# Stick-breaking suffix sums as two single-pass products over a rounded part and its rest, and one activation table set for exponential and logarithm

## The chip, the core and the metric

The kernel runs on one core of a Trainium2 chip. The metric is the device time of one execution in microseconds; lower is better. The core has a matrix engine (PE, which reads its weights from a weight loader, PEld), a vector engine (DVE), an activation engine (ACT), GpSimd (POOL) and a queue that issues transfers (SP). All five run their own instruction streams in order and meet only at semaphores.

## What is computed

The reference is one layer of a decoder: 512 new prompt tokens and 8 decode tokens go through three gated branches (a short convolution, stick-breaking attention, cross-attention to a memory), are merged, and go through a mixture of 32 experts. The change lies in the stick-breaking attention of the prompt, eight heads of width 64:

```python
z = einsum('bqhd,bkhd->bhqk', q, k) * (SB_HEAD_DIM ** -0.5) + sb_bias
causal = k_pos[None, :] < q_pos[:, None]
log_keep = where(causal, log_sigmoid(-z), 0.0)
log_a = log_sigmoid(z) + cumsum(log_keep, axis=3, reverse=True) - log_keep
a = where(causal, exp(log_a), 0.0)
out = einsum('bhqk,bkhd->bqhd', a, v)
```

With softplus sp = -log_keep, the exponent of a weight is z minus the sum of sp over this key and all later keys. That sum over keys is what the text calls the suffix sum.

## The kernel before

The merge of the three branches runs in three phases of eight steps. A step makes one chunk of 128 channels of a branch's gate (`three_pass`, 48 products, line 718) and of its output (`branch`, 24 products, line 848); DVE multiplies both (line 1696) and adds them to the total (line 1698). To keep the precision of fp32 with the fast single-pass type (F32R), every operand is split there into a rounded part (`hi`, an ACT copy) and its rest (`lo`, a DVE subtraction), and hi·hi, lo·hi and hi·lo are summed.

In the second phase each step also carries one head of the stick-breaking attention. Keys lie on the partitions, queries along the free axis, and only the causal part of four key blocks is kept: 512, 384, 256 and 128 columns, 1280 in all. On PE a step of head h runs in this order: gate of the step; in heads 2, 4 and 6 the weighted values of the two heads before (`values`, line 999); the scores of head h+1 (`scores`, line 960); the suffix sums of head h (`suffix_sums`, lines 974 and 979); in heads 2 to 5 the values of two decode tokens (`two_values`, line 898), in heads 6 and 7 four transposes; the branch product. The suffix sums are plain fp32 products of the softplus tile `sp_sb` with a triangle (`tri_from`) inside a key block and with `ones` for the later blocks: ten products per head with 2560 columns, done for key block 0, 1, 3 and then 2. The sums of block 2 stand in the same bank as scores of head h+1, so ahead of them PE waits until ACT has read those scores (`z_read`).

ACT, in order, per step: split of the next gate weights (line 1254) and branch weights (1315), sigmoid of the gate (1310), in heads 2, 4 and 6 a copy of the values (1394), then `front` of head h+1, which reads the scores twice (scaled with bias, line 1378; absolute value, line 1380, which signals `z_read`), takes the exponential (1383) and the logarithm of one plus it (1384); last the weights of head h (exponential, line 1390), for which it waits until POOL has masked `z_sb`. The functions sit in different activation table sets, and a load (ACT_TABLE_LOAD) stands wherever the next function is not in the current set: ahead of the sigmoid, the first exponential, the logarithm and the second exponential.

DVE, in order, per step: the rests of the branch weights (1729) and gate weights (1540), the subtraction of the suffix sums from `z_sb` (1818, 1820), the merge (1696, 1698), the softplus of head h+1 (1797). POOL masks (line 386) the softplus of head h+1 and then the scores of head h, and issues gathers of cached values.

Of the kernel before, what the change touches and what calls it, by code (L numbers as in the profile page):

```python
# [14 lines left out]
F32 = mybir.dt.float32  # L15
F32R = mybir.dt.float32r
I32 = mybir.dt.int32
ALU = mybir.AluOpType
ACT = mybir.ActivationFunctionType
AX = mybir.AxisListType  # L20

P = 128
D = 1024
SEQ = 512
# [45 lines left out]
SCORE_AT = (0, 512, 1024, 896)  # L70
SCORE_N = 1280

SUM_AT = (1536, 2048, 1280, 2432)


def build(nc, io):
    ctx = ExitStack()
    with ctx:
        start = -(-nc.sbuf_base // 64) * 64
# [6 lines left out]
        def place(name, region, offset, shape, dt=F32):  # L86
            return nc.alloc_sbuf_tensor_at(name, [P] + list(shape), dt, offset=at[region] + offset)
# [12 lines left out]
        def sem(name):  # L100
            return ctx.enter_context(nc.semaphore(name))
# [4 lines left out]
        tri_from = misc("tri_from", [P])  # L106
        tri_before = misc("tri_before", [P])
        ones = misc("ones", [P])
# [82 lines left out]
        y_lo = place("y_lo", "ys", 0, [3 * CW, TOK], F32R)  # L191
        w_br_lo = place("w_br_lo", "t", 53632, [RING, CW, P], F32R)
        sp_sb = place("sp_sb", "t", 18432, [2, SCORE_N])
        gate_sb = place("gate_sb", "t", 32768, [2, TOK])
        merged = place("merged", "t", 36992, [KD, TOK])
        qx_hi = place("qx_hi", "t", 36992 + 4 * 4 * TOK, [W], F32R)
# [12 lines left out]
        prob = place("prob", "ys", C0 * chunk, [2, 2, NM])  # L209
        prob_t = place("prob_t", "qk", (V0 - FIRST) * chunk, [2, SEQ])  # L210
        a_sb = place("a_sb", "qk", 0, [2, SCORE_N])


        w1_sb = [place("w1_a", "t", 0, [KD, DE]), place("w1_b", "ws", 16384, [KD, DE]), place("w1_c", "xn", 0, [KD, DE])]
# [83 lines left out]
        acc_all = ctx.enter_context(nc.psum_tensor("acc_all", [P, 8 * 512], F32))  # L298
# [13 lines left out]
        def tok(tt):  # L312
# [23 lines left out]
            "cs_ps", "cs_mx", "cs_exp", "cs_nrm", "ct_ps", "ct_sb", "cy_ps", "cy_sb"))  # L336
        z_ps, z_read, ln_ok, sp_ok, sp_cut, s_ps, t_ok, t_cut, a_ok, y_ps, y_sb = (sem(n) for n in (
            "z_ps", "z_read", "ln_ok", "sp_ok", "sp_cut", "s_ps", "t_ok", "t_cut", "a_ok", "y_ps", "y_sb"))
        zs_ok, zsln_ok, zssp_ok, ss_ps, ts_ok, as_ok = (sem(n) for n in (
            "zs_ok", "zsln_ok", "zssp_ok", "ss_ps", "ts_ok", "as_ok"))  # L340
        zm_ps, zm_mx, pm_exp, pm_ok, pmt_ps, pmt_sb = (sem(n) for n in (
# [353 lines left out]
        def _(pe):  # L695
# [5 lines left out]
            for k in range(KD):  # L701
                mm = turn(cols(2, 384 + k * NB, NB), x_in[0:NB, NT - 1, k * P:(k + 1) * P], NB)
# [3 lines left out]
            for tt in range(NT - 1):  # L706
                pe.wait_ge(xn_ok, tt + 2)
                for k in range(4):
                    mm = turn(bank(4 + k)[:, tok(tt)], x_in[:, tt, k * P:(k + 1) * P], P)
# [20 lines left out]
            for k in range(KD):  # L730
                pe.wait_ge(xt_lo, k + 2)
                if k + 4 < KD:
                    for tt in range(NT - 1):
                        mm = turn(bank(4 + k)[:, tok(tt)], x_in[:, tt, (k + 4) * P:(k + 5) * P], P)
# [3 lines left out]
                mm = three_products(1, k, acc_pair(2))  # L738
# [45 lines left out]
            for m in range(PART1, IN_CHUNKS):  # L784
                project(m, m % RING)
                if m == 16:
# [3 lines left out]
                    for tt in range(NT):  # L790
                        for h in range(XH):
                            mm = pe.matmul(out[0:rows(tt), tt * XH + h:tt * XH + h + 1], qx_sq[:, h, tok(tt)],
                                           ones[:, 0:1], start=True, stop=True)
# [5 lines left out]
                elif m == 19:  # L799
# [5 lines left out]
                    for q in range(2 * CW):  # L805
                        mm = turn(out[:, q * NB:(q + 1) * NB], state[0:NB, q * P:(q + 1) * P], NB)
# [16 lines left out]
                elif m == 27:  # L823
# [3 lines left out]
                    for c in range(CW):  # L827
                        mm = turn(out[0:2 + NB, c * P:(c + 1) * P], proj[:, C0 + c, SEQ - 2:TOK], P)
# [135 lines left out]

            def suffix_sums(h):

                pe.wait_ge(sp_cut, 4 * (h + 1))
                if h >= 1:
                    pe.wait_ge(t_ok, h)

                for kb in (0, 1, 3, 2):
                    if kb == 2 and h + 1 < HEADS:
                        pe.wait_ge(z_read, h + 2)
                    mm = pe.matmul(acc_all[:, SUM_AT[kb]:SUM_AT[kb] + SEQ - kb * P], tri_from[:, :],  # L974
                                   sp_sb[:, h % 2, SCORE_AT[kb]:SCORE_AT[kb] + SEQ - kb * P], start=True, stop=(kb == 3),
                                   skip_group_check=True)
                    for later in range(kb + 1, 4):
                        off = (later - kb) * P
                        mm = pe.matmul(acc_all[:, SUM_AT[kb] + off:SUM_AT[kb] + SEQ - kb * P], ones[:, :],  # L979
                                       sp_sb[:, h % 2, SCORE_AT[later]:SCORE_AT[later] + SEQ - later * P],  # L980
                                       start=False, stop=(later == 3), skip_group_check=True)
                mm.then_inc(s_ps, 1)

            def values(pair):
# [230 lines left out]
        def _(act):  # L1215
# [96 lines left out]
            def split_branch(n, slot, group, loads):  # L1312

                act.wait_ge(br_ld[slot], loads)
                act.activation(w_br_hi[group][:, :, :], w_br[:, slot, :, :], ACT.Copy).then_inc(wb_hi, 1)
# [53 lines left out]

            def front(h):  # L1370

                act.wait_ge(z_ps, h + 1)
                if h >= 2:
                    act.wait_ge(a_ok, h - 1)
                    act.wait_ge(s_ps, h - 1)
                else:
                    act.wait_ge(dot_ok, 2 * NB)
                act.activation(z_sb[:, h % 2, :], acc_all[:, 0:SCORE_N], ACT.Identity, bias=sbias_bc[:, h:h + 1],
                               scale=SB_SCALE)
                act.activation(sp_sb[:, h % 2, :], acc_all[:, 0:SCORE_N], ACT.Abs, bias=sbias_bc[:, h:h + 1],  # L1380
                               scale=SB_SCALE).then_inc(z_read, 1)
                act.wait_ge(z_read, h + 1)
                link(act.activation(sp_sb[:, h % 2, :], sp_sb[:, h % 2, :], ACT.Exp, scale=-1.0))
                act.activation(sp_sb[:, h % 2, :], sp_sb[:, h % 2, :], ACT.Ln, bias=1.0).then_inc(ln_ok, 1)

            def weights(h):
                act.wait_ge(t_cut, 4 * (h + 1))
# [17 lines left out]
            split_branch(KD, 0, 1, 16 * (KD // RING + 1))  # L1405
            split_chunk(IN_CHUNKS + KD + 2)

            act.wait_ge(zs_ok, 1)
            link(act.activation(z_abs[:, :, :, :], zs[:, :, :, :], ACT.Abs))
            link(act.activation(z_abs[:, :, :, :], z_abs[:, :, :, :], ACT.Exp, scale=-1.0))  # L1410
            act.activation(z_abs[:, :, :, :], z_abs[:, :, :, :], ACT.Ln, bias=1.0).then_inc(zsln_ok, 1)
            for h in range(HEADS):
                n = KD + h
                if h >= 1:
                    split_chunk(IN_CHUNKS + n + 2)
                    act.wait_ge(br_ps, n)
                    split_branch(n, n % RING, 1, 16 * (n // RING + 1))
                if h == 1:
                    act.wait_ge(ts_ok, 1)
                    act.activation(a_s[:, :, :, 0:HEADS].rearrange("p j b h -> p (j b) h"),  # L1420
                                   zs[:, :, :, :].rearrange("p j b h -> p (j b) h"), ACT.Exp).then_inc(as_ok, 1)
                sigmoid(n, 6)
                if h >= 2 and h % 2 == 0:
                    stick_out(h // 2 - 1)
                if h + 1 < HEADS:
                    front(h + 1)
                weights(h)
# [83 lines left out]
        def _(dve):  # L1511
# [31 lines left out]
            def rest_chunk(m):  # L1543
                rest(m % RING, m)
# [264 lines left out]
            for h in range(HEADS):  # L1809
                n = KD + h  # L1810
                if h == 0:
                    rest_inputs(1, y_hi_x)
                rest_branch(n, n % RING, 1)
                rest_chunk(IN_CHUNKS + n + 2)

                dve.wait_ge(s_ps, h + 1)
                low, cut_at = SUM_AT[2], SCORE_AT[2]
                dve.tensor_tensor(z_sb[:, h % 2, 0:cut_at], z_sb[:, h % 2, 0:cut_at],
                                  acc_all[:, SUM_AT[0]:SUM_AT[0] + cut_at], ALU.subtract)
                dve.tensor_tensor(z_sb[:, h % 2, cut_at:SCORE_N], z_sb[:, h % 2, cut_at:SCORE_N],  # L1820
                                  acc_all[:, low:low + SCORE_N - cut_at], ALU.subtract).then_inc(t_ok, 1)
                if 2 <= h < 6:
                    two_out(1, 2 * (h - 2))
                elif h >= 6:

                    g = h - 6
                    dve.wait_ge(yt_ps, 3 + g)
                    turned = bank(5).rearrange("p (c s x) -> p c s x", c=CW, s=PER)
                    for c in range(CW):
                        for r in range(2):  # L1830
                            pr = slice(r * HD, (r + 1) * HD)
                            last = dve.tensor_copy(proj[pr, C0 + c, SEQ + PER * g:SEQ + PER * (g + 1)],
                                                   turned[pr, c, :, 2 * c + r])
                    last.then_inc(yt_sb, 1)
                merge(n, merged[:, h, :], acc_pair(6))
                if h + 1 < HEADS:
                    softplus(h + 1)
                if h == 0:
                    dve.wait_ge(ss_ps, 1)
                    per = NB * HEADS  # L1840
                    zs_flat = zs[:, :, :, :].rearrange("p j b h -> p j (b h)")
                    dve.tensor_tensor(zs_flat, zs_flat, cols(5, SUMS_AT, 2 * per).rearrange("p (j n) -> p j n", j=2),
                                      ALU.subtract).then_inc(ts_ok, 1)
# [224 lines left out]
```

## Time and profile before

| | us |
|---|---|
| median of 3 runs | 1253.45 |
| lowest and highest run | 1250.24, 1257.55 |
| span of the profiled execution | 1251.9 |
| PE busy in it | 1072.1 (86%) |
| DVE, ACT, POOL busy | 364.5, 313.5, 104.3 |

The profile is of one execution; the time of that execution outside its span is not given, so the span stands beside the median of the runs. Times in it are counted from the first instruction. Busy times are by engine and overlap; the matrix engine's clock has two levels, 1.2 and 2.4 GHz, shown as a granted clock of 0.50 and 1.00.

### The profile page before, as it was taken

How to read it: one execution, taken by the hardware profiler on the slowest of the kernel's cores; microseconds unless marked ns; L12 is line 12 of the kernel's file. 1: busy time of each engine (PE TensorE's matmuls, PEld its weight loads, DVE VectorE, ACT ScalarE, POOL GpSimd, SP SyncE). 2: the span in 40 equal slices, each digit the busy share in tenths (PEclk: the TensorE clock that was granted, in tenths of full speed). 3: DMA queues.
4: the chain of work that ended last, by engine and by line, in shares of the span. 5: the costliest groups of instructions: out<-in, count | busy, mean ns of one | idle time of the engine just before them, and what ended most of it. 6: DMA issues, size and time to landing. Idle time of an engine off the chain costs nothing.

```text
span 1251.9 us, 15084 instructions
## 1 busy us (share of the span) xinstructions
PE 1072.1 (86%) x6031; PEld 682.9 (55%) x6031; DVE 364.5 (29%) x582; ACT 313.5 (25%) x419; POOL 104.3 (8%) x201
## 2 busy tenths in 40 slices
PE   6999999999999999999965888888888888888880
PEld 5999968887677677994542333333333333333330
DVE  4222336867443334332233111111111111111114
ACT  5323202555386766321120000000101000101000
POOL 0000000022012320000001000000000000000003
PEclk9999999999999999999986988889988889988885
DMA  5624314454311322644065999999999999999605
GB/s 173 236 101 169 122 64 166 136 205 152 135 43 68 93 84 75 255 159 172 35 277 189 381 404 399 401 397 392 400 408 402 397 392 398 399 407 401 256 15 213
DMA packets 56688, 299.53 MB, mean 239 GB/s; under 512 B 7706, under 2 KB 7978, under 8 KB 36100
## 3 DMA queue, kind: packets, MB, share of 16 engines
q1 hardware_dynamic: 41236, 258.94, 52.9%
q0 software_dynamic: 7520, 25.24, 6.5%
q10 hardware_dynamic: 7888, 14.72, 3.5%
q8 instruction: 32, 0.52, 0.2%
q14 instruction: 12, 0.10, 0.0%
HBM read 283.01 MB, written 20.06 MB: 242 GB/s over the span
## 4 chain that ended last, share of the span: by engine, by line
PE 83%; DVE 7%; issue 5%; DMA 3%; ACT 1%; POOL 1%; SPq 0%; POOLq 0%; ACTq 0%; DVEq 0%
PE acc_all L718 24%; PE acc_all L1179 18%; PE acc_all L1194 13%; PE acc_all L697 6%; PE acc_all L848 5%; PE acc_all L1096 4%; PE acc_all L779 2%; DVE xg_t L1987 2%; DVE up_sb L1989 2%; PE acc_all L974 1%; PE acc_all L979 1%; PE acc_all L960 1%; PE acc_all L898 1%; DMA vals<-in_cache_mem_v 1%; PE acc_all L999 1%
## 5 line engine op out<-in xcount | busy, mean ns | idle before, releaser
L718 PE MATMUL acc_all<-xn_hi,w_hi 128*128 128x260 f32 x832 | 173.6, 290 | 10.7 <-DVE gate_sb L1696 6.0
L718 PE MATMUL acc_all<-xn_hi,w_lo 128*128 128x260 f32 x832 | 168.3, 284 | 0.0
L718 PE MATMUL acc_all<-xn_lo,w_hi 128*128 128x260 f32 x832 | 168.0, 284 | 0.0
L718 PEld LDWEIGHTS acc_all<-xn_hi,w_hi 128*128 128x128 f32 x832 | 129.5, 190 | 18.6 <-issue 17.1
L718 PEld LDWEIGHTS acc_all<-xn_lo,w_hi 128*128 128x128 f32 x832 | 129.2, 190 | 0.0
L718 PEld LDWEIGHTS acc_all<-xn_hi,w_lo 128*128 128x128 f32 x832 | 129.0, 190 | 0.0
L1489 ACT ACTIVATE gate_h<-acc_all 128x256 f32<-128x256 f32 x32 | 12.3, 384 | 315.9 <-PE acc_all L697 315.9
L1989 DVE COPY up_sb<-acc_all 128x512 f32<-128x512 f32 x32 | 22.1, 690 | 232.9 <-PE acc_all L1180 232.9
L1179 PE MATMUL acc_all<-w_a,xg_t 128*64 128x512 f32 x176 | 80.5, 612 | 8.7 <-DVE xg_t L1987 8.7
L1179 PE MATMUL acc_all<-w_b,xg_t 128*64 128x512 f32 x176 | 77.9, 595 | 8.7 <-DVE xg_t L1987 8.7
L1540 DVE TENSOR_TENSOR w_lo<-w_raw,w_hi 128x1024 fp32r<-128x1024 f32 x52 | 63.4, 1221 | 64.1 <-ACT w_hi L1254 63.9
L1987 DVE COPY xg_t<-acc_all 128x512 f32<-128x512 f32 x32 | 22.1, 692 | 203.1 <-PE acc_all L697 203.1
L1180 PE MATMUL acc_all<-w_a,xg_t 128*64 128x512 f32 x176 | 80.6, 612 | 0.0
L1180 PE MATMUL acc_all<-w_b,xg_t 128*64 128x512 f32 x176 | 77.9, 595 | 0.0
L1179 PE MATMUL acc_all<-w_c,xg_t 128*64 128x512 f32 x160 | 70.8, 595 | 7.8 <-DVE xg_t L1987 7.8
L1180 PE MATMUL acc_all<-w_c,xg_t 128*64 128x512 f32 x160 | 70.8, 595 | 0.0
L1194 PE MATMUL acc_all<-w_b,act_t 128*64 128x512 f32 x88 | 56.9, 806 | 15.7 <-issue 15.7
L1194 PE MATMUL acc_all<-w_a,act_t 128*64 128x512 f32 x88 | 56.8, 805 | 15.7 <-issue 15.7
L1492 ACT ACTIVATE y_out<-acc_all 128x512 f32<-128x512 f32 x32 | 19.1, 597 | 200.2 <-PE acc_all L1196 200.2
L1194 PE MATMUL acc_all<-w_c,act_t 128*64 128x512 f32 x80 | 51.8, 807 | 14.3 <-issue 14.3
L1196 PE MATMUL acc_all<-w_b,act_t 128*64 128x512 f32 x88 | 57.0, 807 | 0.0
L1196 PE MATMUL acc_all<-w_a,act_t 128*64 128x512 f32 x88 | 57.0, 807 | 0.0
(344 smaller groups left out, 1663.8 us busy)
## 6 DMA issues: line engine op xcount, KB each, us to landing
w_a<-in_w SPq DMA_DIRECT2D x44, 1024.0 KB, 9.9
w_b<-in_w SPq DMA_DIRECT2D x44, 1024.0 KB, 10.1
w_c<-in_w SPq DMA_DIRECT2D x40, 1024.0 KB, 9.9
w_raw<-in_w_in SPq DMA_DIRECT2D x52, 512.0 KB, 3.5
w_a<-in_w SPq DMA_DIRECT2D x11, 2048.0 KB, 11.6
w_b<-in_w SPq DMA_DIRECT2D x11, 2048.0 KB, 11.6
w_c<-in_w SPq DMA_DIRECT2D x10, 2048.0 KB, 11.8
y_dram<-y_out ACTq DMA_DIRECT2D x64, 128.0 KB, 8.6
```

Of the source, the lines that this page charges most:

```text
L697: return pe.transpose(out, in_, ident[0:k, 0:k])
L718: mm = pe.matmul(out[:, a, :], w[:, slot, k, :], x[:, k, a * HALF_TOK:(a + 1) * HALF_TOK], start=first, stop=last)
L779: mm = pe.matmul(out, mem_t[:, k, mt * P:(mt + 1) * P], w_mem[:, k, half * W:(half + 1) * W], start=(k == 0), stop=(k == KD - 1))
L848: mm = pe.matmul(out[:, a, :], w, x[:, a * HALF_TOK:(a + 1) * HALF_TOK], start=begin, stop=end)
L1096: mm = pe.matmul(bank(n % 4), merged[:, k, tok(tt)], w_o[:, k, half * 512:(half + 1) * 512], start=(k == 0), stop=(k == KD - 1))
L1179: pe.matmul(bank(5)[0:CAP, :], xg_t[:, slot, k, :], w1_sb[w][:, k, :], start=(k == 0), stop=(k == KD - 1))
L1180: mm = pe.matmul(bank(5)[CAP:P, :], xg_t[:, slot, k, :], w3_sb[w][:, k, :], start=(k == 0), stop=(k == KD - 1))
L1194: pe.matmul(bank(7)[0:CAP, :], act_t[:, slot, c, :], w2_sb[w][:, c, 0:DE], start=(c == 0), stop=(c == CW - 1))
L1196: mm = pe.matmul(bank(7)[CAP:P, :], act_t[:, slot, c, :], w2_sb[w][:, c, DE:D], start=(c == 0), stop=(c == CW - 1))
L1540: dve.tensor_tensor(w_lo[:, slot, :, :], w_raw[:, slot, :, :], w_hi[:, slot, :, :].bitcast(F32), ALU.subtract).then_inc(split_lo, 1)
L1987: dve.tensor_copy(xg_t[:, slot, :, :], bank(4).rearrange("p (k t) -> p k t", k=KD)).then_inc(xgt_sb, 1)
L1989: dve.tensor_copy(up_sb[:, slot, :], bank(5)).then_inc(up_ok, 1)
```

## The change

The suffix sums are taken over two F32R tiles: `sp_hi`, the rounded softplus, and `sp_lo`, what the rounding left, which replaces the softplus in its own place. Each of the ten products of a head becomes two. ACT makes `sp_hi` in a new step `split_sums`, DVE makes `sp_lo`, and PE waits for that. The triangle and the ones are copied to F32R once. `front` now begins with an explicit load of a table set that holds both exponential and logarithm.

```diff
@@ suffix_sums(h), PE
-                pe.wait_ge(sp_cut, 4 * (h + 1))
+                pe.wait_ge(sp_lo_ok, h + 1)
                 if h >= 1:
                     pe.wait_ge(t_ok, h)
                 for kb in (0, 1, 3, 2):
                     if kb == 2 and h + 1 < HEADS:
                         pe.wait_ge(z_read, h + 2)
-                    mm = pe.matmul(acc_all[...], tri_from[:, :], sp_sb[...], start=True, stop=(kb == 3), ...)
+                    for sp, hi in ((sp_hi[:, :], True), (sp_lo[:, h % 2, :], False)):
+                        mm = pe.matmul(acc_all[...], tri_r[:, :], sp[...], start=hi, stop=(kb == 3 and not hi), ...)
                     for later in range(kb + 1, 4):
-                        mm = pe.matmul(acc_all[...], ones[:, :], sp_sb[...], start=False, ...)
+                        for sp, hi in ((sp_hi[:, :], True), (sp_lo[:, h % 2, :], False)):
+                            mm = pe.matmul(acc_all[...], ones_r[:, :], sp[...], start=False, ...)
@@ front(h), ACT
+                act.preload_act_table_set("natural_log_exp_and_others")
                 act.wait_ge(z_ps, h + 1)
@@ ACT, new
+            def split_sums(h):
+                act.wait_ge(sp_cut, 4 * (h + 1))
+                if h >= 1:
+                    act.wait_ge(s_ps, h)
+                act.activation(sp_hi[:, :], sp_sb[:, h % 2, :], ACT.Copy).then_inc(sp_hi_ok, 1)
@@ ACT, once before head 0
+            act.activation(tri_r[:, :], tri_from[:, :], ACT.Copy)
+            act.activation(ones_r[:, :], ones[:, :], ACT.Copy)
@@ ACT, step of head h
                     split_branch(n, n % RING, 1, 16 * (n // RING + 1))
+                split_sums(h)
                 if h == 1:
                     act.wait_ge(ts_ok, 1)
                     act.activation(a_s[...], zs[...], ACT.Exp).then_inc(as_ok, 1)
                 sigmoid(n, 6)
@@ DVE, step of head h
                 rest_chunk(IN_CHUNKS + n + 2)
+                dve.wait_ge(sp_hi_ok, h + 1)
+                dve.tensor_tensor(sp_lo[:, h % 2, :], sp_sb[:, h % 2, :], sp_hi[:, :].bitcast(F32), ALU.subtract
+                                  ).then_inc(sp_lo_ok, 1)
                 dve.wait_ge(s_ps, h + 1)
```

## Rows read from the trace of the kernel before

**Rows 1.** The page: span, and the chain that ended last by engine.
```profile
span 1251.9 us, 15084 instructions
...
PE 83%; DVE 7%; issue 5%; DMA 3%; ACT 1%; POOL 1%; SPq 0%; POOLq 0%; ACTq 0%; DVEq 0%
```

**Rows 2.** Chain of waits, head 3: start, length, engine, line, count.
```profile
400.69 0.71 DVE gate_sb L1696
...
401.53 6.00 PE acc_all L718 x48
407.53 2.35 PE acc_all L960 x8
409.88 1.05 PE acc_all L974 x2
...
414.41 1.84 PE acc_all L898 x8
...
419.43 0.71 DVE gate_sb L1696
```

**Rows 3.** Timeline of ACT, head 3: start, length, line, tiles, idle before.
```profile
405.62 1.28 ACT L1390 ACTIVATE a_sb<-z_sb 128x1280 f32<-128x1280 f32 x1 [5.42 <-POOL z_sb L386]
406.80 1.04 ACT L1254 ACTIVATE w_hi<-w_raw 128x1024 fp32r<-128x1024 f32 x1
407.75 0.61 ACT L1315 ACTIVATE w_br_hi_x<-w_br 128x512 fp32r<-128x512 f32 x1
408.38 1.28 ACT L1310 ACT_TABLE_LOAD   x1
409.67 0.60 ACT L1310 ACTIVATE gate_sb<-acc_all 128x520 f32<-128x520 f32 x1
410.17 1.32 ACT L1378 ACTIVATE z_sb<-acc_all,sbias_bc 128x1280 f32<-128x1280 f32 x1
411.38 1.33 ACT L1380 ACTIVATE sp_sb<-acc_all,sbias_bc 128x1280 f32<-128x1280 f32 x1
```

**Rows 4.** Timeline of DVE, head 3.
```profile
402.03 1.48 DVE L1797 SCALAR_TENSOR_TENSOR sp_sb<-z_sb,sp_sb 128x1280 f32<-128x1280 f32 x1
...
409.00 1.22 DVE L1540 TENSOR_TENSOR w_lo<-w_raw,w_hi 128x1024 fp32r<-128x1024 f32 x1
```

**Rows 5.** Chain of waits: head 1's merge start, then where sums end, heads 1 and 4.
```profile
362.97 0.71 DVE gate_sb L1696
...
376.66 2.89 PE acc_all L848 x24
...
435.46 1.84 PE acc_all L898 x8
```

**Rows 6.** Chain of waits: end of sums in head 0, sums of head 7.
```profile
359.99 2.89 PE acc_all L848 x24
...
485.44 0.86 PE acc_all L974 x2
...
489.82 1.22 DVE z_sb L1818
```

**Rows 7.** Timeline of DVE: last rest of weights in heads 0 and 7.
```profile
356.90 1.22 DVE L1540 TENSOR_TENSOR w_lo<-w_raw,w_hi 128x1024 fp32r<-128x1024 f32 x1
...
486.92 1.22 DVE L1540 TENSOR_TENSOR w_lo<-w_raw,w_hi 128x1024 fp32r<-128x1024 f32 x1
```

**Rows 8.** Timeline of ACT: decode softplus ahead of head 0, second load.
```profile
352.22 1.28 ACT L1411 ACT_TABLE_LOAD   x1
```

**Rows 9.** Windows: length, busy by engine (instructions), granted clock, DMA share, GB/s.
```profile
401.53:420.27 18.74, 17.79 (x109) 13.80 (x109) 6.87 (x9) 13.46 (x12) 6.39 (x12) 1.00 0.32 99
...
338.70:345.50 6.80, 6.10 (x16) 3.22 (x14) 0.37 (x4) 5.99 (x6) 0.00 (x0) 0.52 0.01 2
905.50:908.70 3.20, 1.00 (x6) 0.57 (x5) 1.53 (x3) 0.38 (x1) 0.00 (x0) 0.96 1.02 373
908.70:911.90 3.20, 3.18 (x8) 1.10 (x10) 0.00 (x0) 0.00 (x0) 0.00 (x0) 0.50 1.02 430
```

More of the change, by code:

```diff
@@ L193, in build @@
         sp_sb = place("sp_sb", "t", 18432, [2, SCORE_N])
+        sp_lo = place("sp_lo", "t", 18432, [2, SCORE_N], F32R)
         gate_sb = place("gate_sb", "t", 32768, [2, TOK])
@@ L211, in build @@
         a_sb = place("a_sb", "qk", 0, [2, SCORE_N])
+        sp_hi = place("sp_hi", "qk", 10240, [SCORE_N], F32R)
+        tri_r = place("tri_r", "qk", 15360, [P], F32R)
+        ones_r = place("ones_r", "qk", 15872, [P], F32R)
         w1_sb = [place("w1_a", "t", 0, [KD, DE]), place("w1_b", "ws", 16384, [KD, DE]), place("w1_c", "xn", 0, [KD, DE])]
@@ L338, in build @@
             "z_ps", "z_read", "ln_ok", "sp_ok", "sp_cut", "s_ps", "t_ok", "t_cut", "a_ok", "y_ps", "y_sb"))
+        sp_hi_ok, sp_lo_ok = sem("sp_hi_ok"), sem("sp_lo_ok")
         zs_ok, zsln_ok, zssp_ok, ss_ps, ts_ok, as_ok = (sem(n) for n in (
@@ L973, in suffix_sums @@
                         pe.wait_ge(z_read, h + 2)
-                    mm = pe.matmul(acc_all[:, SUM_AT[kb]:SUM_AT[kb] + SEQ - kb * P], tri_from[:, :],
-                                   sp_sb[:, h % 2, SCORE_AT[kb]:SCORE_AT[kb] + SEQ - kb * P], start=True, stop=(kb == 3),
-                                   skip_group_check=True)
+                    for sp, hi in ((sp_hi[:, :], True), (sp_lo[:, h % 2, :], False)):
+                        mm = pe.matmul(acc_all[:, SUM_AT[kb]:SUM_AT[kb] + SEQ - kb * P], tri_r[:, :],
+                                       sp[:, SCORE_AT[kb]:SCORE_AT[kb] + SEQ - kb * P], start=hi, stop=(kb == 3 and not hi),
+                                       skip_group_check=True)
                     for later in range(kb + 1, 4):
                         off = (later - kb) * P
-                        mm = pe.matmul(acc_all[:, SUM_AT[kb] + off:SUM_AT[kb] + SEQ - kb * P], ones[:, :],
-                                       sp_sb[:, h % 2, SCORE_AT[later]:SCORE_AT[later] + SEQ - later * P],
-                                       start=False, stop=(later == 3), skip_group_check=True)
+                        for sp, hi in ((sp_hi[:, :], True), (sp_lo[:, h % 2, :], False)):
+                            mm = pe.matmul(acc_all[:, SUM_AT[kb] + off:SUM_AT[kb] + SEQ - kb * P], ones_r[:, :],
+                                           sp[:, SCORE_AT[later]:SCORE_AT[later] + SEQ - later * P],
+                                           start=False, stop=(later == 3 and not hi), skip_group_check=True)
                 mm.then_inc(s_ps, 1)
```

## The prediction

> **What bounds the kernel now.** First the page's chain: PE holds 83% of it, over a span of 1251.9 us [rows 1]. The change touches only the second phase, the eight head steps, so the next view is the chain inside one such step. In head 3 it never leaves PE but for the merge: gate products from 401.53, scores of the next head from 407.53, suffix sums from 409.88, two decode tokens' values from 414.41 and the branch after them, and the next merge at 419.43 [rows 2]. PE is busy for 17.79 of 18.74 us at a granted clock of 1.00, which is 2.4 GHz; ACT for 13.46, DVE for 6.87 [rows 9]. So the sums, 414.41 - 409.88 = 4.53 us, lie on the path in full, and a shorter sum is worth its whole saving as long as PE stays the bound. The last view is then the timelines of ACT and DVE, to see whether the new operands can be there in time. They can't.
>
> I count from the start of a step's merge on DVE (400.69 for head 3). All of the chain below hangs on it: softplus, POOL's masks, then ACT's weights at 405.62, for which ACT had idled 5.42 us [rows 2, 3]. In that frame the sums begin at 9.19 and end at 13.72.
>
> **The products.** Ten fp32 products with 2560 columns become twenty single-pass ones with 5120. 48 single-pass products of 260 columns take 6.00 us, 125 ns each, 0.48 ns a column [rows 2]: 5120 x 0.48 = 2.46 us. The trace shows no single-pass product narrower than 260. Eight of the twenty have 128 columns: 62 ns each by the column rate, 125 if they cost what a 260-wide one does. I take the middle, 94 ns, so 2.46 + 8 x 0.032 = 2.7 us, with 2.5 and 3.0 as nearby bounds. The far bound prices every piece of 128 or 256 columns at today's rate, 4.53/2560 = 1.77 ns a column: 2560 such columns make 4.53, the other 2560 make 1.23, in all 5.8 us. I stay by the 260-wide row, as 256 columns are nearest to it. PE thus saves 1.8 us a head, 15 us over eight. Of the 2.7 us, key block 2, behind `z_read`, has 768 columns: 768 x 0.48 + 2 x 0.032 = 0.43 us (0.37 to 1.36). The other blocks take 2.3.
>
> **The new operands.** ACT's copy to `sp_hi` has 1280 elements. An SBUF activation of this size took 1.28 us [rows 3]. It stands behind the branch-weight split, which ends at 408.36, 7.67 in the frame; neighbours overlap by 0.09 [rows 3], so it runs from 7.58 to 8.86. Its input was masked long before (POOL masks it ahead of what released the weights). The subtraction on DVE is priced by the softplus, same size, 1.48 us [rows 4]. It is queued behind the rest of the gate weights, which ends at 410.22, 9.53 in the frame [rows 4]: from 9.45 to 10.93. From DVE's end to PE's first product the chain shows 401.53 - 401.40 = 0.13 us [rows 2]; the sums begin at 11.07 instead of 9.19, PE idles 1.9 us, and the first three blocks end near 13.4. Alone that would be covered by the shorter sums. Behind DVE's new wait stands only the subtraction of the sums, which can't run earlier.
>
> **The table loads.** Gone are the load for the logarithm and that for the weights' exponential; the load for the first exponential moves. The two that go lie beside other work: after them ACT waits 5.42 us for POOL [rows 3]. They are worth nothing. The moved one costs. It stood between the score reads and the exponential; now it stands ahead of the reads. On ACT after the copy (8.86): load 1.28 to 10.16, sigmoid 0.60 to 10.78, load 1.28 to 12.08, first read, the second 1.21 later, and its 1.33 us end at 14.64 (20 ns between a load and its neighbours, as now [rows 3]). Before, the reads ended at 412.71, 12.02 in the frame, ahead of block 2. Now PE waits for them: block 2 from 14.77 to 15.20, against a sum that ended at 13.72. What follows on PE is unchanged, so head 3 is 1.5 us longer. The path is now merge, softplus, masks, weights, two splits, copy, two loads, sigmoid, two reads.
>
> A rule of the Trainium skill would put the load higher. ScalarE: Activation LUTs, "What ACT_TABLE_LOAD costs", gives a switch 1283 ns and a drain of about 1380 ns. The trace has the first number and not the second: sigmoid starts 0.01 us after its load ends [rows 3]. By that rule the new load would cost 1.4 us more in heads 1 to 6, and the sum below would be some 8 us higher.
>
> **The sum.** Where the sums end, new less old, gives each step's change, as all behind is the same.
> - Heads 3 and 5: +1.5 each.
> - Head 1 has no decode values ahead of its branch, and its sums ended at 376.66 - 362.97 = 13.69 [rows 5]. A small exponential on ACT (0.2) stands behind the copy: 15.4, +1.7.
> - Heads 2, 4 and 6 have 2.3 us of values ahead of the scores, so the sums ended at 435.46 - 419.43 = 16.03 in head 4 [rows 2, 5], the others alike. ACT has the copy of the values more, 0.61 less the overlap [rows 3]: 15.20 + 0.52 = 15.72, -0.3 each. PE's 1.8 us saved go to waiting for the reads.
> - Head 7 makes no scores and waits for no reads. Its gate weights' rest ends at 488.14 [rows 7]; less 0.08, plus 1.48 and 0.13, sums start at 489.69 where they started at 485.44 [rows 6]. With 2.7 they end 492.4, against 489.8: +2.6. All that follows (subtraction, masks, weights, values) is on the chain.
> - Head 0: two loads go from the decode softplus ahead of it [rows 8], two small copies come (0.2 each after overlap) and the chain ahead moves by 0.1, so DVE reaches its last rest 2.1 earlier, done at 358.12 - 2.1 = 356.0 [rows 7]. Rest of the softplus to 357.5, sums from 357.6 to 360.3 against 359.99 [rows 6]: +0.3.
>
> In all 0.3 + 1.7 + 3.0 - 0.9 + 2.6 = +6.7 us. Third phase and experts hang on PE's end and shift with it; no transfer is moved.
>
> **PE's clock.** After a stretch from 905.5 with 1.00 us of work in 3.2, the clock fell to 0.50, 1.2 GHz, and the next 3.2 us of dense products did half their work [rows 9]: 1.6 us lost. Head 7 now has 4.2 us without any product before its sums, so I add 1.6 there. In heads 0, 1, 3 and 5 the gap is 1.9 us, behind the scores; I add nothing for them, as sums at half speed would still mostly end before the reads. Forecast: 1251.9 + 6.7 + 1.6 = 1260.2 on the span, and with the 1.5 us between this span and the runs' median 1262.
>
> **The rivals.**
> 1. *The clock falls in every step.* A longer fall, 6.8 us at 0.52, stands from 338.7 [rows 9]. If each of the eight steps loses 1.6 us, it is 6 to 7 x 1.6 = 10 more: 1272. Against it: in heads 2, 4 and 6 the gap is only some 1.3 us between dense work. TensorE: Matmul & The Clock Gate of the Trainium skill ("Why this matters for your kernels") also warns of idle gaps between bursts; the rows agree. Narrow products at the far bound end in the same place (heads 1 to 6 about 1.5 to 2 each).
> 2. *The moved load costs twice.* If a pause as long as the load itself (1.28 us) comes with it, since it now stands ahead of a wait and of a read of PE's sums, heads 1 to 6 lose 7.7 us more: 1270. The loads seen have no such pause [rows 3]. This is the drain of the Trainium skill's ScalarE: Activation LUTs.
> 3. *The load doesn't stand ahead of the reads* (it is placed at the first exponential, as now). Reads end at 13.36; block 2 is done by 13.9 in heads 3 and 5 (+0.2), 14.1 in head 1 (+0.4), 14.4 in heads 2, 4, 6 (-1.6). With heads 0 and 7 it is -1.1, with the clock +0.5: 1254, no change. It decides from the reads' end: no later than 13.4 in the frame. For it: loads are put at the first user today. Against it: the diff writes this one out.
> 4. *PE stays the bound.* Copy and subtraction are hidden and block 2 doesn't wait: 8 x 1.8 = 15 less, 1239. Against it stand the 11.07 and 14.64 above, made of rows.
>
> **How the numbers follow.** The forecast has 0.58, rivals 1 to 4 have 0.17, 0.04, 0.13, 0.08. Within the forecast a quarter falls under 1259.7, which is 0.5% over the median and about what a measurement can tell from no change. Slower: 0.43 + 0.17 + 0.04 = 0.64; same: 0.15 + 0.13 = 0.28; faster: 0.08. The range goes from rival 3 to rival 1, 1252 to 1273, and leaves out rival 4 and the tails. The forecast's own is 1257 to 1267.
>
> **What would show it.** In the trace after: two ACT loads a step, not four, one ahead of the first read of the scores; sums of head 3 starting about 11.1 after the merge, block 2 about 14.8; head 2 and 4 steps about 20.7 long, 3 and 5 about 20.2; a 4 us gap in head 7, with 0.50 behind it. The prediction is wrong if PE has no wait ahead of block 2, if the sums take over 3 us, or if the clock falls in most steps.

## The result and the profile after

The changed kernel takes 1265.38 us (median; 1264.49 to 1268.87) against 1253.57: a ratio of 1.0101, 95% interval 1.0072 to 1.0129. It is slower, as forecast, by 11.8 us where 8.3 were worked out; 1265.4 lies in the range. The interval is 9.0 to 16.2 us, and the 8.3 lie just under it.

The page of the profile after, its span, its busy row and its chain by engine (compare [rows 1]):

```profile
span 1262.6 us, 15093 instructions
...
PE 1066.0 (84%) x6031; PEld 687.9 (54%) x6031; DVE 376.1 (30%) x590; ACT 303.2 (24%) x413; POOL 104.3 (8%) x201
...
PE 71%; issue 14%; DVE 6%; POOL 3%; DMA 3%; ACT 1%; POOLq 0%; SPq 0%; ACTq 0%; DVEq 0%
```

PE and ACT are busy for less time than before (1072.1 and 313.5 us), and the span is 10.7 us longer. PE's share of the chain falls from 83% to 71%; "issue", time in which an engine waited for nothing that the profile shows, rises from 5% to 14% [rows 1].

ACT in head 3, kernel after (start, length, line; answers to [rows 3]):

```profile
411.52 1.27 ACT L1405 ACTIVATE a_sb<-z_sb 128x1280 f32<-128x1280 f32 x1 [8.42 <-POOL z_sb L391]
...
413.65 0.61 ACT L1322 ACTIVATE w_br_hi_x<-w_br 128x512 fp32r<-128x512 f32 x1
414.17 1.25 ACT L1399 ACTIVATE sp_hi<-sp_sb 128x1280 fp32r<-128x1280 f32 x1
415.44 1.28 ACT L1317 ACT_TABLE_LOAD   x1
416.73 0.60 ACT L1317 ACTIVATE gate_sb<-acc_all 128x520 f32<-128x520 f32 x1
417.36 1.28 ACT L1379 ACT_TABLE_LOAD   x1
418.65 1.33 ACT L1386 ACTIVATE z_sb<-acc_all,sbias_bc 128x1280 f32<-128x1280 f32 x1
419.88 1.32 ACT L1388 ACTIVATE sp_sb<-acc_all,sbias_bc 128x1280 f32<-128x1280 f32 x1
```

DVE in heads 3 and 4, kernel after: the merge that starts head 3's frame, the rest of the softplus, the next merge.

```profile
406.58 0.70 DVE L1715 TENSOR_TENSOR gate_sb<-gate_sb,acc_all 128x520 f32<-128x520 f32 x1 [2.79 <-PE acc_all L853]
...
416.04 1.49 DVE L1835 TENSOR_TENSOR sp_lo<-sp_sb,sp_hi 128x1280 fp32r<-128x1280 f32 x1
...
427.13 0.70 DVE L1715 TENSOR_TENSOR gate_sb<-gate_sb,acc_all 128x520 f32<-128x520 f32 x1 [2.43 <-PE acc_all L853]
```

PE, kernel after: the first product of block 2 in head 2, the first of the sums in head 3, the first of block 2 in head 3, the first of the sums in head 7; in brackets how long PE had been idle and what released it.

```profile
400.55 0.39 PE L980 MATMUL acc_all<-sp_hi,tri_r 128*128 128x256 f32 x1 [1.22 <-ACT sp_sb L1388]
...
417.58 0.50 PE L980 MATMUL acc_all<-sp_hi,tri_r 128*128 128x512 f32 x1 [1.80 <-DVE sp_lo L1835]
...
421.40 0.43 PE L980 MATMUL acc_all<-sp_hi,tri_r 128*128 128x256 f32 x1
...
498.76 0.79 PE L980 MATMUL acc_all<-sp_hi,tri_r 128*128 128x512 f32 x1 [4.19 <-DVE sp_lo L1835]
```

The reader sees the path of the prediction in rows. Counted from the merge at 406.58, the copy ends at 8.84, the second load at 12.06 and the reads at 14.62. PE idles for DVE's rest 1.80 us ahead of the sums of head 3 and 4.19 us ahead of those of head 7, and for the reads 1.22 us ahead of block 2 in head 2 (line 1388 signals `z_read`). In head 3 PE has no wait ahead of block 2: its sums run at half speed and come to it at 421.40, 0.2 us after the reads end (421.20), so there the late operands and the reads end together. ACT waits for POOL in front of the weights for 8.42 us where it waited 5.42 [rows 3]; most of the 3.0 us more is the two loads of 1.28 us that are saved.

Where the time went can be read off the starts of the merges' first instruction on DVE (line 1696 before, 1715 after). A step of head h goes from one to the next; head 0's is counted from the last merge of the first phase (334.41 and 335.26).

```
step of head        0      1      2      3      4      5      6      7    sum
before          28.56  16.68  21.04  18.74  21.04  18.74  19.39  14.59  158.78
after           29.64  20.49  21.19  20.55  20.82  20.56  19.26  19.56  172.07
difference       1.08   3.81   0.15   1.81  -0.22   1.82  -0.13   4.97   13.29
```

The first phase ends 0.85 us later in this execution, the steps add 13.3, and 3.4 come back after them; 0.85 + 13.3 - 3.4 is the 10.7 between the spans. What comes back can't be put down to the change: from the last merge of this phase to the end the eleven profiles of this text take 755.3 to 758.7 us, and the two compared here happen to be the shortest (after) and the longest (before). It lies mostly in the first expert, where the clock rises earlier in the execution after than in that before. Windows of 6.5 us from the first expert's start, before and then after (length, busy by engine, granted clock third from the end):

```profile
674.30:680.80 6.50, 6.49 (x18) 1.99 (x20) 0.00 (x0) 0.00 (x0) 0.92 (x1) 0.58 0.25 75
```

```profile
688.50:695.00 6.50, 6.49 (x24) 2.09 (x26) 0.00 (x0) 0.00 (x0) 0.92 (x1) 0.79 0.32 90
```

A part of what the steps add is PE's clock. Windows of the kernel after: heads 1 to 7, the falls in heads 0, 1 and 3, head 7's sums.

```profile
365.00:512.00 147.00, 124.94 (x803) 104.11 (x803) 59.69 (x79) 84.41 (x80) 32.01 (x76) 0.93 0.22 71
346.50:353.40 6.90, 5.72 (x26) 5.75 (x27) 2.63 (x3) 6.72 (x11) 1.03 (x4) 0.51 0.00 0
377.20:384.10 6.90, 6.47 (x31) 6.29 (x30) 1.55 (x2) 5.06 (x4) 0.00 (x0) 0.51 0.01 2
418.30:421.60 3.30, 3.30 (x16) 3.30 (x15) 0.00 (x0) 3.26 (x4) 0.00 (x0) 0.50 0.10 40
498.76:503.93 5.17, 5.17 (x22) 4.98 (x23) 0.00 (x0) 1.06 (x1) 0.00 (x0) 0.54 0.00 0
```

Head 3 before ran at 1.00 throughout [rows 9]. Now the clock is at 0.50, 1.2 GHz, in part of heads 1, 3, 5 and 7, each time in or just behind a pause of PE ahead of the sums. Head 0 had a fall before too [rows 9].

### The profile page after: what moved, and what is told of

It is laid out like the page before. It is cut to its first block, busy times and chain, and to the rows that moved or that the text cites. A ratio compares the mean times of both kernels' runs of the same rounds, so it can differ in the third digit from the quotient of the medians.

```text
span 1262.6 us, 15093 instructions
## 1 busy us (share of the span) xinstructions
PE 1066.0 (84%) x6031; PEld 687.9 (54%) x6031; DVE 376.1 (30%) x590; ACT 303.2 (24%) x413; POOL 104.3 (8%) x201
## 4 chain that ended last, share of the span: by engine, by line
PE 71%; issue 14%; DVE 6%; POOL 3%; DMA 3%; ACT 1%; POOLq 0%; SPq 0%; ACTq 0%; DVEq 0%
PE acc_all L723 20%; PE acc_all L1186 18%; PE acc_all L1201 13%; PE acc_all L702 6%; PE acc_all L1103 4%; PE acc_all L853 3%; PE acc_all L784 2%; DVE up_sb L2011 2%; DVE xg_t L2009 2%; POOL vals L606 1%; DMA vals<-in_cache_mem_v 1%; DMA x_in<-in_x_prompt 1%; DMA yb<-y_dram,dest_i 1%; POOL z_sb L391 1%; PE acc_all L903 1%
## 5 line engine op out<-in xcount | busy, mean ns | idle before, releaser
L723 PEld LDWEIGHTS acc_all<-xn_hi,w_lo 128*128 128x128 f32 x832 | 130.2, 191 | 0.0
L1186 PE MATMUL acc_all<-w_a,xg_t 128*64 128x512 f32 x176 | 79.2, 603 | 8.7 <-DVE xg_t L2009 8.7
L1187 PE MATMUL acc_all<-w_a,xg_t 128*64 128x512 f32 x176 | 79.2, 604 | 0.0
L1201 PE MATMUL acc_all<-w_a,act_t 128*64 128x512 f32 x88 | 55.3, 787 | 15.7 <-issue 15.7
L1261 ACT ACTIVATE w_hi<-w_raw 128x1024 fp32r<-128x1024 f32 x52 | 54.4, 1048 | 6.7 <-DMA w_raw<-in_w_in 6.4
```

Of the source, the lines that this page charges most:

```text
L723: mm = pe.matmul(out[:, a, :], w[:, slot, k, :], x[:, k, a * HALF_TOK:(a + 1) * HALF_TOK], start=first, stop=last)
L1186: pe.matmul(bank(5)[0:CAP, :], xg_t[:, slot, k, :], w1_sb[w][:, k, :], start=(k == 0), stop=(k == KD - 1))
L1187: mm = pe.matmul(bank(5)[CAP:P, :], xg_t[:, slot, k, :], w3_sb[w][:, k, :], start=(k == 0), stop=(k == KD - 1))
L1201: pe.matmul(bank(7)[0:CAP, :], act_t[:, slot, c, :], w2_sb[w][:, c, 0:DE], start=(c == 0), stop=(c == CW - 1))
L1261: act.activation(w_hi[:, slot, :, :], w_raw[:, slot, :, :], ACT.Copy).then_inc(split_hi, 1)
```

## The experiments

**The load behind the reads.** In `front`, only the explicit load moves:

```diff
-                act.preload_act_table_set("natural_log_exp_and_others")
                 act.wait_ge(z_ps, h + 1)
                 ...                       # two reads of the scores
                 act.wait_ge(z_read, h + 1)
+                act.preload_act_table_set("natural_log_exp_and_others")
                 link(act.activation(sp_sb[...], sp_sb[...], ACT.Exp, scale=-1.0))
```

> The explicit load of the set with exponential and logarithm stands behind the two reads of the scores instead of ahead of them; all else as in the changed kernel (1265.4 us). Theory, the reads end 1.29 us later for it and block 2 of the sums waits for them: reads end about 13.4 us after the merge's start instead of 14.6, heads 1 to 6 shorten by some 1.2 each, about 1258. Rival, the late operands (copy and rest) set the end: no change, 1265. Rival, the falls of the clock are the whole loss: about 1265 as the gap ahead of the sums stays.

Measured 1260.25 us, ratio to the kernel before 1.0052 (1.0033 to 1.0071): 5 us better, 7 were expected. ACT in head 3, whose merge starts at 405.43:

```profile
415.59 0.60 ACT L1317 ACTIVATE gate_sb<-acc_all 128x520 f32<-128x520 f32 x1
416.09 1.32 ACT L1385 ACTIVATE z_sb<-acc_all,sbias_bc 128x1280 f32<-128x1280 f32 x1
417.30 1.33 ACT L1387 ACTIVATE sp_sb<-acc_all,sbias_bc 128x1280 f32<-128x1280 f32 x1
418.65 1.28 ACT L1389 ACT_TABLE_LOAD   x1
```

The reads end at 13.20 instead of 14.62, and heads 2, 4 and 6 shorten by 1.0 each as expected (20.18, 19.82, 18.24). Heads 3 and 5 stay at 20.55: there the sums themselves now end late, since the clock falls in them as well (0.50 from 417 to 420). So the load's place is a part of the loss, 3 us over heads 2, 4 and 6, and the late operands, by way of the clock, another. Heads 1 and 7 are shorter as well in this profile (18.55 and 18.86 against 20.49 and 19.56): the falls of the clock in them last 3.4 us instead of 6.8. Whether that is the load's doing isn't shown; head 7 makes no scores and has no such load.

**The sums without the shared set.** The explicit load is deleted; the loads stand as before the change.

> The new sums with the activation tables as before the change: no explicit load, loads at the first exponential, the logarithm and the weights. Theory, the loads that the change saves lie beside other work, so this equals the kernel with the load behind the reads: 1258, within 2 us of it. Rival, the saved loads are worth their 1.28 us each: some 2 us a head more than that kernel, 1270 and over.

Measured 1262.02 us, ratio 1.0062 (1.0040 to 1.0084), against 1260.25 with the set behind the reads. The intervals overlap, so the 1.8 us between the two aren't clear of the noise, and the rival's 2 us a head is out. In the profiles heads 2 to 6 last the same to 0.02 us (20.18, 20.53, 19.82, 20.58, 18.24 here): there the saved loads are worth nothing. Heads 1 and 7 are 1.1 and 1.4 us longer here (19.69, 20.30); the clock's falls in them last 6.8 us, against 3.4.

**The shared set without the sums.** The kernel before with the explicit load at the start of `front`.

> The kernel before with the explicit load at the start of the front and nothing else of the change. Theory: reads of the scores end at 13.3 us after the merge's start instead of 12.0, PE comes to block 2 at 13.2, so heads 1, 3 and 5 lose 0.2 or so each and the others nothing: 1254 to 1255, no change against 1253.6. Rival, the load ahead of the reads costs by itself: 1.3 us in each of seven heads, 1262.

Measured 1256.81 us, ratio 1.0017 (1.0000 to 1.0034). Against 1254.58 for the kernel before beside it that is 2.2 us, at the edge of the noise. Steps of heads 2, 4 and 6 are unchanged to 0.05 (21.05, 21.05, 19.44); those of heads 1, 3 and 5 are 0.9, 0.7 and 0.7 longer (17.59, 19.41, 19.42), not 0.2. PE in head 3, merge at 404.10:

```profile
416.76 0.39 PE L974 MATMUL acc_all<-sp_sb,tri_from 128*128 128x128 f32 x2
417.60 0.70 PE L974 MATMUL acc_all<-sp_sb,tri_from 128*128 128x256 f32 x2 [0.45 <-ACT sp_sb L1381]
```

The load ahead of the reads alone makes PE wait 0.45 us ahead of block 2. So it is not free even by itself. In heads 2, 4 and 6 it costs nothing here and 1.0 us each once the copy stands ahead of it, as the first experiment shows.

**The rounded part alone.** The sums take `sp_hi` only: ten products, and PE waits for ACT's copy instead of DVE's rest. The rest's part of the sums is left out.

> The sums leave out the rest: ten products of the rounded part, PE waits for the ACT copy instead of DVE's rest; the rest is still computed and not used. Theory, heads 1 to 6 wait for the reads of the scores all the same, so the step from merge to merge stays within 0.5 us of the changed kernel's wherever the clock stays up; head 7 starts its sums 2.1 us earlier and halves them, head 0 gains 1 or so: about 1259. Rival, the late rest and the doubled products are the loss: 2 us or more in every head, 1247.

Measured 1265.82 us, ratio 1.0098 (1.0067 to 1.0128): as slow as with all twenty products. PE in head 3 (merge at 404.26), block 2, and the windows from there:

```profile
418.92 0.58 PE L980 MATMUL acc_all<-sp_hi,tri_r 128*128 128x256 f32 x1 [4.19 <-ACT sp_sb L1388]
```

```profile
417.50:424.30 6.80, 5.38 (x16) 2.26 (x17) 2.25 (x3) 3.91 (x4) 0.00 (x0) 0.51 0.00 0
424.30:437.00 12.70, 11.75 (x88) 9.71 (x87) 5.26 (x6) 5.21 (x6) 6.21 (x12) 1.00 0.41 119
```

With half the products and no wait for DVE, block 2 starts at 14.66, where it started at 14.82 with all of them, and DVE reads the sums at 15.38 instead of 15.58. So the reads alone are enough to set the end in heads 1 to 6, without the rest and with half the products. The second half of the expectation failed: the time did not fall to 1259. PE now idles 4.19 us ahead of block 2, its clock falls to 0.51 for 6.8 us and takes the decode values and the start of the branch with it; heads 2 to 5 last 22.6, 22.6, 23.4 and 21.8. Head 7 did shorten, from 19.56 to 14.12.

**PE kept busy in its pauses.** Products whose result is overwritten, into the places of the next results:

```diff
                 if h >= 1:
                     pe.wait_ge(t_ok, h)
+                    keep_busy((0, 12, 0, 12, 0, 12, 0, 30)[h], acc_all[:, SUM_AT[0]:SUM_AT[0] + HALF_TOK])
+                pe.wait_ge(sp_lo_ok, h + 1)
                 ...
                     if kb == 2 and h + 1 < HEADS:
+                        if h >= 1:
+                            pe.wait_ge(gt_sb, KD + h + 1)
+                            keep_busy(8, bank(6)[:, 0:HALF_TOK])
                         pe.wait_ge(z_read, h + 2)
```

> The changed kernel with products that nobody reads put where PE waits: ahead of the sums 12 of 260 columns in heads 1, 3 and 5 and 30 in head 7 (1.4 and 3.6 us), ahead of block 2 eight (1 us) in heads 1 to 6; they go to PSUM places that are overwritten next. If the clock's falls in the steps cost what I read (head 1 2.1 us, heads 3 and 5 0.3 each, head 7 2.4): the granted clock stays at 1.00 through heads 1 to 7 and the time falls by 4 to 5, 1260 to 1261, still slower than before. Rival, the clock is the whole loss: 1254 or less. Rival, the clock costs nothing here: 1265 to 1267.

Measured 1261.09 us, ratio 1.0055 (1.0034 to 1.0075). Heads 1 to 7 in one window, then the first product of head 7's sums and the first behind them:

```profile
365.00:510.00 145.00, 134.38 (x938) 112.75 (x938) 61.04 (x80) 87.04 (x82) 32.00 (x76) 1.00 0.25 78
```

```profile
496.31 0.50 PE L989 MATMUL acc_all<-sp_hi,tri_r 128*128 128x512 f32 x1 [0.57 <-DVE sp_lo L1844]
...
499.14 0.62 PE L702 MATMUL acc_all<-ident,y_four 128*128 128x128 f32 x4
```

The granted clock is 1.00 throughout instead of 0.93. Steps of heads 1 to 7: 18.56, 21.19, 20.37, 20.83, 20.35, 19.25, 17.41, in all 4.5 us less than in the kernel after, of which head 1 gives 1.9, head 7 2.2, heads 3 and 5 0.2 each. So of the 12.2 us that the change adds in heads 1 to 7 the falls cost 4.5, and the waits the other 7.7. TensorE: Matmul & The Clock Gate of the Trainium skill ("Why this matters for your kernels") warns of idle gaps between bursts; here the trace agrees, with 4.5 us, behind pauses of 1.8 us ahead of the sums in heads 1, 3 and 5 and of 4.19 us in head 7.

**The copy and the rest early.** `split_sums` of head h+1 goes between `front(h + 1)` and `weights(h)` on ACT, the rest behind the softplus of head h+1 on DVE; head 0 stays:

```diff
@@ ACT
-                split_sums(h)
+                if h == 0:
+                    split_sums(0)
                 ...
                     front(h + 1)
+                    split_sums(h + 1)
                 weights(h)
@@ DVE, end of the step
+                if h + 1 < HEADS:
+                    rest_sums(h + 1)
```

> The changed kernel with the copy to the rounded part of head h+1 on ACT right behind the front and ahead of the weights of head h, where ACT waits for POOL anyway, and the rest on DVE right behind the softplus of head h+1. Theory: the path to the reads loses the copy (1.25 us, less 0.2 to 0.3 by which the weights now start later), reads end about 13.7, block 2 of heads 1 to 6 about 1 us earlier; sums start when PE comes to them, so head 7 loses its 4.2 us gap and the fall of the clock with it: heads 1 to 6 shorten by 1 each and more where the clock fell, head 7 by 4 to 5, in all 10 to 13: 1253 to 1256. Rival, the order on ACT doesn't matter, as the same work is done: 1265.

Measured 1255.21 us, ratio 1.0011 (1.0000 to 1.0022), as expected: no change against the kernel before, 10 us under the kernel after, from an order alone. Heads 1 to 7 take 131.1 us together, against 142.4 after and 130.2 before; 6.3 of the gain lie in head 7, whose step falls to 13.24.

**Both.** The early copy and rest, and the load behind the reads.

> Both: the copy and the rest early, as above, and the load behind the reads. Theory: reads end at 12.4 after the merge's start, block 2 starts then in heads without values, ends 12.9 against 13.7 before the change; in heads 2, 4 and 6 PE comes to block 2 at 13.9 and ends at 14.4 against 16.0; head 7 ends its sums 1.7 earlier: 0.8 x 3 + 1.6 x 3 + 1.7 = 9 us under the kernel before, 1243 to 1246. Rival, something else of the change still holds it (the doubled products, POOL, DVE's longer queue): 1253 or more.

Measured 1248.21 us, ratio 0.9946 (0.9928 to 0.9964), faster than either kernel, some 2 us short of what was expected. In this order the load's place is worth 7 us (1255.21 against 1248.21). ACT, then PE, in head 3, merge at 402.18:

```profile
406.14 1.28 ACT L1399 ACTIVATE sp_hi<-sp_sb 128x1280 fp32r<-128x1280 f32 x1 [6.16 <-POOL sp_sb L391]
407.32 1.26 ACT L1405 ACTIVATE a_sb<-z_sb 128x1280 f32<-128x1280 f32 x1
...
413.07 1.32 ACT L1387 ACTIVATE sp_sb<-acc_all,sbias_bc 128x1280 f32<-128x1280 f32 x1
414.41 1.28 ACT L1389 ACT_TABLE_LOAD   x1
```

```profile
411.31 0.50 PE L980 MATMUL acc_all<-sp_hi,tri_r 128*128 128x512 f32 x1
...
414.45 0.39 PE L980 MATMUL acc_all<-sp_hi,tri_r 128*128 128x256 f32 x1 [0.62 <-ACT sp_sb L1387]
```

The copy lies in ACT's idle time ahead of the weights, the reads end at 12.21, the sums start without a wait at 9.13, and PE's pause ahead of block 2 is 0.62 us. Steps of heads 1 to 7 are 16.15, 20.18, 18.08, 19.79, 18.09, 18.24, 13.23: 6.5 us under those before.

**The early order with the old tables, and the same kernel again.** The last kernel without its explicit load, and the last kernel once more.

> The early copy and rest, with the activation tables as before the change (no explicit load, a load where a function is missing). Theory: here the load for the weights' exponential is put behind the early copy and so on the path (merge, softplus, mask, copy, load, weights), it delays the weights and the reads by up to 1.28 us a head, so the shared set is worth 5 to 9 us in this order, though it was worth next to nothing in the changed kernel's order: 1254 to 1257 against 1248 with the load behind the reads. Rival, the loads are hidden in any order: 1248 to 1250.

> The kernel with the early copy and rest and the load behind the reads once more, beside the one with the old tables on the same chip: 1247 to 1249, 0.5% under the kernel before.

Measured 1264.6 us, ratio 1.0086 (1.0057 to 1.0115), and 1247.25 us, ratio 0.9942 (0.9922 to 0.9963), as expected. ACT of the kernel with the old tables, head 3, merge at 405.19:

```profile
409.15 1.28 ACT L1398 ACTIVATE sp_hi<-sp_sb 128x1280 fp32r<-128x1280 f32 x1 [4.89 <-POOL sp_sb L391]
410.45 1.28 ACT L1404 ACT_TABLE_LOAD   x1
411.74 1.27 ACT L1404 ACTIVATE a_sb<-z_sb 128x1280 f32<-128x1280 f32 x1
```

The load for the weights, which in the kernel before and in the sums without the set lies in ACT's idle time, now stands on the path, and the sums of heads 3 and 5 end 1.4 to 1.8 later (14.41 and 14.79 against 12.98). The set is worth 17 us in this order, twice the most that was expected. Its profiled execution is its shortest (1259.3, the others 1263.9 to 1265.5), with falls of the clock in heads 3 and 5, heads 1 to 7 together 12 us longer than in the kernel it is compared with, and a head 0 of 32.6 us against 29.5; what the longer ones lose beyond that is not in the trace and stays open.

## Why the prediction came out right

**What bounds it, and the new operands: right.** The reads' end was forecast at 14.64 after the merge and came at 14.62; the copy's end at 8.86, and came at 8.84; the sums' first product in head 3 at 11.07, and came at 11.00. The rounded part alone shows that the reads are enough to set the end, and moving the load shows that its place counts. One sign that the prediction gave for itself is only half there: PE waits ahead of block 2 in heads 0, 1, 2, 4 and 6, but not in heads 3 and 5, where its half-speed sums end together with the reads. Rival 4 is out by the waits of 1.80 and 1.22 us.

**The products: right, a little low.** With the clock up (the kernel kept busy) the sums of head 7 take 496.31 to 499.14, 2.8 us, where 2.7 was forecast; block 2 takes 0.47 of it (forecast 0.43), and 0.6 behind a wait (400.55 to 401.15 in head 2). From the start of a 128-column product, the unknown of the sum, to the next start it is 60 to 120 ns, 92 on the mean of the eight (94 was taken). The far bound of 5.8 us is out. In head 3, where the clock fell, the sums take longer, 417.58 to 422.05.

**The table loads: right.** The two that go are worth next to nothing in this order; the moved one costs, and behind a load whose successor waits for nothing there is no pause over 0.02 us in any run (417.36 + 1.28 = 418.64, the read starts at 418.65). So the drain that the Trainium skill's ScalarE: Activation LUTs ("What ACT_TABLE_LOAD costs") gives isn't seen here, and rival 2 falls. Rival 3 was run as an experiment: the load behind the reads gives 1260.25, not the 1254 worked out for it, which had no fall of the clock in heads 1, 3 and 5. The waits were as reckoned, and the falls of the clock in heads 1, 3, 5 and 7 came on top.

**The steps.** Without the falls, that is from the kernel kept busy, heads 1 to 7 change by 1.9, 0.2, 1.6, -0.2, 1.6, -0.1 and 2.8; forecast were 1.7, -0.3, 1.5, -0.3, 1.5, -0.3, 2.6. The sum is 7.7 against 6.4: the waits were under-sized by 1.3.

**The clock: the term that was too small.** The prediction gave 1.6 us to head 7 and nothing to heads 0, 1, 3 and 5, "as sums at half speed would still mostly end before the reads". The falls in heads 1 to 7 cost 4.5 us. That reason held in heads 3 and 5, where the fall cost 0.2 each. It failed in head 1: the clock came back only at 384.1, 6.8 us after it fell, so the branch products behind the sums ran at half speed too, which cost 1.9; in head 7 the fall cost 2.2. Rival 1 had the mechanism with all eight heads and 1272; it happened behind the new pauses in four. Counted with the fall in head 0, which the kernel before has too, that is five steps of eight, so by the letter another sign that the prediction gave for being wrong ("the clock falls in most steps") came true; what the falls cost stayed far below rival 1's 10 us.

**Head 0: too small, and right in its start by luck.** Forecast +0.3, measured +1.1. PE's gate and first sum, and DVE's rest, kernel after:

```profile
347.68 0.77 PE L723 MATMUL acc_all<-xn_hi,w_hi 128*128 128x260 f32 x2 [4.29 <-ACT proj L1414]
...
358.49 0.50 PE L980 MATMUL acc_all<-sp_hi,tri_r 128*128 128x512 f32 x1
```

```profile
356.44 1.49 DVE L1835 TENSOR_TENSOR sp_lo<-sp_sb,sp_hi 128x1280 fp32r<-128x1280 f32 x1
```

The sums were to start at 357.6, with the first phase's 0.85 at 358.45, and start at 358.49, but not for the forecast reason: DVE's rest is done at 357.93 and PE doesn't wait for it. PE itself is late, as its gate began behind a pause of 4.29 us and the clock was at 0.50 from 346.5 to 353.4. In the profiles head 0 lasts between 28.1 and 33.2 us, whatever was done to the sums, so one profile doesn't tell how much of the 1.1 belongs to the change.

**What came back later** (3.4 us, the first expert's clock) was not in the sum. It made the profiled span look closer to the forecast than the steps were, and that is luck: 13.3 in the steps against 8.3 forecast. The 5.0 between them are the waits (1.3), the clock in heads 1 to 7 (4.5 against 1.6) and head 0 (0.8), all to the same side. So the mechanism was right, and the sizes were low.

## What to carry to other kernels

Before making an engine's work shorter, look whether its new operands, and everything queued ahead of the next release it waits for, come from an engine that sits on a longer path: here some 14 us of saved products (1.7 in each of eight heads) turned into waits, and the same instructions in another order gave 17 us back. A table load belonged behind the instruction that frees another engine's memory, and a preparatory copy into the idle time ahead of a wait, not behind it. A pause that a shorter product leaves on PE can cost twice, since the clock can fall in or behind it, as it did here in four heads.

## What was not expected

Less work made the kernel no faster: with half the products left out the time stayed at 1265.8 us, as the longer pause (4.19 us) brought the clock to 0.51 for 6.8 us in head 3, and the decode values and the start of the branch behind it ran at half speed. And unread products in the pauses, eight to thirty at a time, shortened the time by some 4 us.
